# Zero products of TensorE ahead of the first split-feature products

**Profile.** The page is one execution under the profiler, slowest core; times in us unless marked ns, Lnnn a source line. Parts: engine busy times, 40 slices in busy tenths (PEclk is TensorE's granted clock), DMA queues, the critical chain, the costliest instruction groups (busy, mean ns, idle before and its releaser), DMA issues.

```text
span 2530.8 us, 36725 instructions
## 1 busy us (share of the span) xinstructions
PE 2307.5 (91%) x16146; PEld 2093.1 (83%) x16146; DVE 1293.1 (51%) x1453; ACT 871.5 (34%) x886; POOL 127.1 (5%) x68
## 2 busy tenths in 40 slices
PE   6999788997999887999799979999799898889997
PEld 5887637997999646999799878998799795878996
DVE  3559417544554253544455554554555686535544
ACT  3313305334333132333333343333333443123332
POOL 0157100000000000000000000000000020000000
PEclk8999898999999999999899989999899997999998
DMA  7339512553455111455355314554355340014551
GB/s 296 114 133 402 214 52 103 182 182 143 152 182 181 64 69 67 153 181 183 123 184 186 146 69 148 183 185 158 122 186 189 132 175 32 1 43 156 188 186 50
DMA packets 52477, 373.05 MB, mean 147 GB/s; under 512 B 5728, under 2 KB 6752, under 8 KB 7840
## 3 DMA queue, kind: packets, MB, share of 16 engines
q1 hardware_dynamic: 51584, 367.78, 39.6%
q0 software_dynamic: 800, 3.93, 0.4%
HBM read 370.64 MB, written 1.05 MB: 147 GB/s over the span
## 4 chain that ended last, share of the span: by engine, by line
PE 85%; DVE 8%; ACT 3%; DMA 2%; issue 1%; POOL 0%; SPq 0%; DVEq 0%; ACTq 0%; POOLq 0%
PE PS L351 11%; PE PS L352 11%; PE PS L353 11%; PE PS L191 5%; PE PS L307 4%; PE PS L380 3%; PE PS L381 3%; PE PS L382 3%; PE PS L366 3%; PE PS L365 3%; PE PS L364 3%; PE PS L1174 2%; PE PS L289 2%; PE PS L290 2%; PE PS L291 2%; PE PS L272 2%
## 5 line engine op out<-in xcount | busy, mean ns | idle before, releaser
L473 DVE TENSOR_TENSOR ring_r<-ring,AR_r 128x2048 fp32r<-128x2048 f32 x274 | 628.0, 2298 | 591.3 <-ACT AR_r L467 591.2
L467 ACT ACTIVATE AR_r<-ring 128x2048 fp32r<-128x2048 f32 x274 | 521.6, 1910 | 598.8 <-PE PS L353 221.0
L351 PE MATMUL PS<-AR_r 128*128 128x256 f32 x2240 | 635.2, 284 | 0.0
L352 PE MATMUL PS<-AR_r 128*128 128x256 f32 x2240 | 634.7, 283 | 0.0
L353 PE MATMUL PS<-AR_r,ring_r 128*128 128x256 f32 x2240 | 634.6, 283 | 0.0
L351 PEld LDWEIGHTS PS<-AR_r 128*128 128x128 f32 x2240 | 429.7, 192 | 1.4
L352 PEld LDWEIGHTS PS<-AR_r 128*128 128x128 f32 x2240 | 429.7, 192 | 1.4
L353 PEld LDWEIGHTS PS<-AR_r,ring_r 128*128 128x128 f32 x2240 | 429.6, 192 | 0.0
L503 ACT ACTIVATE AR<-PS 128x512 f32<-128x512 f32 x77 | 46.0, 597 | 356.4 <-PE PS L353 285.4
L365 PE MATMUL PS<-AR_r 128*128 128x256 f32 x528 | 149.5, 283 | 0.0
L364 PE MATMUL PS<-AR_r 128*128 128x256 f32 x528 | 149.5, 283 | 0.0
(11 more groups left out here) (362 smaller groups left out, 3678.7 us busy)
## 6 DMA issues: line engine op xcount, KB each, us to landing
ring<-stream SPq DMA_DIRECT2D x346, 1024.0 KB, 4.8
X<-xt SPq DMA_DIRECT2D x1, 2048.0 KB, 9.7
AR<-bias POOLq DMA_DIRECT2D x1, 1536.0 KB, 6.6
AR<-pt POOLq DMA_DIRECT2D x2, 512.0 KB, 3.8
out<-X SPq DMA_DIRECT2D x1, 1024.0 KB, 4.8
SM<-small SPq DMA_DIRECT2D x1, 545.0 KB, 3.9
AR<-invc SPq DMA_DIRECT2D x1, 512.0 KB, 15.2
X<-negl POOLq DMA_DIRECT2D x1, 512.0 KB, 4.0
```

The source lines that it names most:

```text
L351: pe.matmul(o, w_hi, X_HI[:, k, :], start=(k == 0), stop=False)
L352: pe.matmul(o, w_hi, X_LO[:, k, :], start=False, stop=False)
L467: act.activation(w_hi_of(tag, i), ring[:, n % SLOTS, :], ACT.Identity).then_inc(split_hi, 1)
L473: dve.tensor_tensor(RING_R[:, n % SLOTS, :], ring[:, n % SLOTS, :], w_hi_of(tag, i), ALU.subtract).then_inc(split_lo, 1)
```

**Starting point.**

| engine | busy us | share of the span |
|---|---|---|
| TensorE products (PE) | 2307.5 | 91% |
| VectorE (DVE) | 1293.1 | 51% |
| ScalarE (ACT) | 871.5 | 34% |

**Computes.**

```python
f = (silu(h @ wg) * (h @ wu)) @ wd                    # the feed-forward parts: ffn0 .. ffn5
x = layer_norm(ALPHA * x + 0.5 * f, g, b)             # second block; RMS norms in the first
x = x + sigmoid(x @ ple_wg + ple_bg) * (p @ ple_wp)   # ple2, ple3: end of a layer of the second block
proj = x @ c_w_in                                     # mix3_in
```

**Modification.** A new helper issues products of a 128x128 tile of zeros (float32) by itself into the first 128 columns of a PSUM bank that the following real product clears. `pe_chunks_as_features_come` issues 24 of them ahead of its first wait, in all stages but ffn4. `pe_norm` issues six if its tag is one of six names. The calls of `pe_norm` pass the tags mix0, mix0_post, ffn0_pre, ffn0_lat, ffn0_ctx, mix1, mix1_post, ffn1_pre and ffn1_lat; the norms of ffn2 to ffn5, mix2 and mix3 go through `pe_layernorm`.

```diff
         def pe_norm(pe, tag, cols, bank=None):
 
             bank = norm_bank(cols) if bank is None else bank
+            if tag in ("ffn2", "mix2", "ffn3", "ffn4", "mix3", "ffn5"):
+                pe_idle_turns(pe, bank, 6)
             for k in range(DT):
...
+        def pe_idle_turns(pe, bank, turns):
+
+            for _ in range(turns):
+                pe.matmul(PS[:, bank, 0:P], ZERO[:, :], ZERO[:, :], start=True, stop=True)
+
         def pe_chunks_as_features_come(pe, tag, chunks, banks):
+
+            if tag != "ffn4":
+                pe_idle_turns(pe, banks[0], 24)
 
             for i in chunks:
                 pe.wait_ge(split_lo, SPLIT_BASE[tag] + i + 1)
```

**Outcome.** New time over old: 1.0052, so slower.

The changed kernel takes 2545.22 us (median of five runs) beside 2532.55 us for the kernel before: ratio 1.0052, 95% interval 1.0032 to 1.0072. It is slower, by about 13 us. The span of the profiled execution grew from 2530.8 to 2543.4 us.

A forecast was written before the change was run, and what follows sets the result against it. It took TensorE, busy 91% of the span, to bound the kernel, so a delayed first product moves the end as much. Terms of -2.9 + 8.2 + 15.6 = +21 us gave 2553 us, range 2545 to 2559.

The forecast's parts named there:

- The six products of the norm are never issued: In `pe_norm`: no call passes one of the six tags, so its six zero products are never issued.
- The clock is won where zeros fill an idle wait: In ffn0_lat, ffn0_ctx and ffn1_lat: real products save 2.6, 1.6 and 2.3 us; net change -0.1, -1.6 and -1.2 us.
- ffn2 gains nothing: In ffn2: the wait is 14.6 us, the zeros end some 9 us early, the clock falls again; change 0.
- the zeros' cost: 24 zeros take about 5.7 us at full clock, twice that at half; ffn3 and ffn5 lose 4.1 us each.
- +5.2 per stage: In ple2, mix3_in and ple3: zeros last 7.5 to 8.5 us, 0.55 us is free, real products save 1.8 to 2.5.
- The way to no loss that was named: In all nine stages: 24 zeros take 2.85 us, half the price; the time is then about 2537 us.

**Why the prediction was right in its sign and too large.**

**The main cause.** The change is slower because in five stages (ffn3, ple2, mix3_in, ffn5, ple3) 24 zero products, 5.3 to 6.7 us long, stand in TensorE's order ahead of products that could have started after 0.5 to 1.6 us. Each of these stages grew by 3.4 to 3.5 us, 17.3 us in sum, and TensorE's work behind them hardly waits for anything, so the end moved as well. With the zeros in those five stages alone the kernel took 2548.26 us (ratio 1.0062); with the zeros in the first four stages alone it took 2528.81 us (0.9989), beside 2532.13 us for the kernel before, measured with them. The two parts, +16.1 and -3.3 us, add up to +12.8 us, beside +12.7 for the whole change.

**The six products of the norm are never issued: right.** All 432 added records are two for each of 216 products, which are 24 in nine stages; no call of `pe_norm` has one of the six names.

**The clock is won where zeros fill an idle wait: right.** In ffn0_ctx the granted clock before was 0.75 over the idle 6.6 us and 0.50 (the lower of the two levels, 1.2 GHz) in the products after; with zeros it stayed at 1.00 throughout, through a last idle gap of 1.3 us. ffn0_lat, ffn0_ctx and ffn1_lat gained 0.7, 1.5 and 1.7 us where 0.1, 1.6 and 1.2 were forecast. The last two gains are clear: without zeros these stages took 19.4 to 20.1 and 18.0 to 19.2 us in four traces, with them 17.9 and 16.3. That of ffn0_lat is not: without zeros it took 15.6 to 17.1 us, with them 16.3 to 16.4. The Trainium skill, page "TensorE: Matmul & The Clock Gate", section "What's actually happening", says that the default state is throttled and that activity releases the throttle; the trace agrees: across 14.7 us of zero products in ffn2 the clock stayed at 1.00, where across the idle wait before the change it fell (mean 0.68).

**ffn2 gains nothing: right.** The forecast was that the zeros would end early in a wait of 14.6 us and the clock fall again. 24 zeros ended 9.3 us ahead of the first product and the clock was back at 0.50. With 64 zeros, which fill the wait, ffn2's real products ran at the full level and the stage was 1.9 us shorter.

**What was mis-sized: the zeros' cost.** The forecast was +21 us; the stages sum to +13.5. The measured 2545.22 us lies 0.2 us inside the stated range of 2545 to 2559, and two of its five runs lie below that range. That it falls inside is luck: the sign and the mechanism were right, the size was not. Two terms were too large.

- One zero product was put at 0.24 us, from 32 records of other float32 products in 3.80 us; it took 0.22 us (5.28 us for 24). Those 32 records follow a wait of 1.98 us, and a few of their starts stand wider apart; the eight records behind them take 0.89 us (2169.45 to 2170.34 in the trace of before), which is 0.22 us a product already. That explains most of ffn3 and ffn5, +3.5 instead of +4.1 us, and about 0.4 us in each other stage where the zeros outlast the wait.
- In ple2, mix3_in and ple3 the forecast let the zeros run at half clock for about 6 us, as the real products did before, and so last 7.5 to 8.5 us (by its own price of a zero, 6 us at half clock make it 8.7); +5.2 per stage. They lasted 6.7, 6.3 and 5.9 us, and each stage grew by only 3.4 us. The step that failed was to take the time of the rise from a trace in which TensorE paused for 0.55 us between transposes and products. Before, the clock rose 9.0 us after the last twelve transposes of ple2 began; with 24 zeros and no pause, 5.5 us after, which is 3 us after the first zero. With just two zero products in each of these three stages, enough to close the pause, it rose after 5.7 us as well, and the stages became shorter by 1.5, 1.1 and 0.8 us. So those three stages had a clock to win too, but two products were enough; with 24 they are 4.9, 4.5 and 4.2 us longer than with two. Whether the early rise comes from the closed pause or from the kind of product in it stays open.

**The way to no loss that was named**, zeros at half their price (2.85 us for 24), did not occur: they cost 5.28 us.

**What to carry to other kernels.**

Filler products cost what they outlast the wait by, and give back at most what the products behind them lose at the lower clock (1.5 to 2.6 us a stage here). In ffn1_lat zeros of 5.28 us in a wait of 4.6 us outlast it by 0.7 us and still win 1.7. Count the idle time ahead of each use, and size the filler by it, stage by stage. One fixed number for all stages was too many for waits of 0.5 to 1.6 us (+3.4 to +3.5 us each) and too few for one of 14.6 us (24 products gained nothing, 64 gained 1.9 us). Where the clock is already at its full level across the wait, as in ffn3 and ffn5, nothing is there to be won.

A higher busy share or mean clock is no sign of gain, since filler raises both: busy time went from 91% to 92% of the span, the clock from 0.952 to 0.956, and the kernel became slower. The Trainium skill, page "Perfetto Trace Analysis", section "Identifying the Most-Contended Engine", advises against the busy share of the products and for that of the weight loads, together with the floating-point work done as a share of the peak; here the weight loads' share rose too, from 83% to 84%, since each zero product loads weights.

**What the runs showed of the hardware that was not expected.**

- In ple2, with the clock down, it rose 9.0 us after the transposes began where a pause of 0.55 us followed them, and after 5.5 and 5.7 us where zero products stood in the place of the pause.
- That is no general rule. In the kernel before, pauses of 2.3 us ahead of ffn3's last twelve transposes and 1.6 us behind them left the clock at 1.00. In the kernel with 64 zeros in ffn2 it fell there all the same, in a part that this edit doesn't touch: the twelve transposes took 2.79 us instead of 1.50, and the clock was up again 3.2 us after they began, although a pause of 0.55 us lay behind them (0.50 from 1542.80 to 1546.00, 1.00 from 1546.16). ffn5 in the kernel with two zeros shows the same. What decides between these cases stays open.
- Executions differ by several microseconds before the first stage that the change touches: the first L289 or L299 product, with no zeros ahead of it, started at 405.0, 406.2, 407.5 and 413.8 us in four profiled executions. Single times of kernels that differ by a few microseconds can't be compared; stretches inside the trace can, where the same stretch comes out alike in the traces that don't change it (ple2 without zeros: 17.1 us in three traces).
